# The sample's projections on split weights, with both parts of h in one stationary operand

**Trace summary.** The page is one execution under the profiler, slowest core; times in us unless marked ns, Lnnn a source line. Parts: engine busy times, 40 slices in busy tenths (PEclk is TensorE's granted clock), DMA queues, the critical chain, the costliest instruction groups (busy, mean ns, idle before and its releaser), DMA issues.

```text
span 1331.6 us, 22585 instructions
## 1 busy us (share of the span) xinstructions
PE 1309.2 (98%) x9031; PEld 1209.0 (91%) x9031; DVE 1024.9 (77%) x1670; ACT 571.4 (43%) x976; POOL 102.1 (8%) x85
## 2 busy tenths in 40 slices
PE   6999999999999999999999999999999999999998
PEld 3999999977678999999999999998677799999998
DVE  3499988957676998989969998985776788956532
ACT  5334344334545543434344343432454554434431
POOL 1000000202102200000110000011130130000000
PEclk9999999999999999999999999999999999999999
DMA  9987689736323676779757776985442347655751
GB/s 336 299 266 223 210 236 282 261 112 210 137 95 103 191 231 202 230 218 283 227 155 219 222 221 201 290 261 185 164 166 97 110 131 226 204 144 142 191 157 40
DMA packets 323319, 262.23 MB, mean 197 GB/s; under 512 B 8320, under 2 KB 288464, under 8 KB 322960
## 3 DMA queue, kind: packets, MB, share of 16 engines
q1 hardware_dynamic: 322128, 257.65, 63.3%
q0 software_dynamic: 1088, 3.15, 0.6%
HBM read 256.31 MB, written 4.46 MB: 196 GB/s over the span
## 4 chain that ended last, share of the span: by engine, by line
PE 94%; DVE 2%; SPq 1%; DMA 1%; POOL 1%; DVEq 0%; issue 0%; ACT 0%; ACTq 0%
PE ps L658 24%; PE ps L660 24%; PE ps L659 24%; PE ps L893 4%; PE ps L856 3%; PE ps L898 3%; PE ps L894 3%; PE ps L696 1%; PE ps L823 1%; PE ps L919 1%; PE ps L680 1%; PE ps L774 1%; PE ps L775 1%; PE ps L779 1%; DMA first_raw<-in_w_ada 1%; SPq L547 1%
## 5 line engine op out<-in xcount | busy, mean ns | idle before, releaser
L1475 DVE TENSOR_TENSOR w_lo<-raw,w_hi 128x1024 fp32r<-128x1024 f32 (+1 forms) x304 | 387.0, 1314 | 46.3 <-ACT w_hi L1168 44.9
L658 PE MATMUL ps<-h_hi,w_hi 128*128 128x322 f32 x1344 | 418.7, 312 | 0.0
L660 PE MATMUL ps<-h_hi,w_lo 128*128 128x322 f32 x1344 | 417.1, 310 | 0.0
L659 PE MATMUL ps<-h_lo,w_hi 128*128 128x322 f32 x1344 | 416.3, 310 | 0.0
L1168 ACT ACTIVATE w_hi<-raw 128x1024 fp32r<-128x1024 f32 (+1 forms) x304 | 324.5, 1115 | 201.5 <-PE ps L660 180.9
L658 PEld LDWEIGHTS ps<-h_hi,w_hi 128*128 128x128 f32 x1344 | 253.4, 189 | 3.9 <-issue 3.5
L659 PEld LDWEIGHTS ps<-h_lo,w_hi 128*128 128x128 f32 x1344 | 254.3, 189 | 0.0
L660 PEld LDWEIGHTS ps<-h_hi,w_lo 128*128 128x128 f32 x1344 | 252.5, 188 | 0.0
L1232 ACT ACTIVATE t_buf<-t_buf,shift_w 128x256 f32<-128x256 f32 (+1 forms) x176 | 65.9, 422 | 358.5 <-DVE t_buf L1566 358.5
L658 PE MATMUL ps<-g_hi,w_hi 128*128 128x320 f32 x704 | 218.2, 310 | 0.0
L659 PE MATMUL ps<-g_lo,w_hi 128*128 128x320 f32 x704 | 217.2, 309 | 0.0
(11 more groups left out here) (206 smaller groups left out, 1525.4 us busy)
## 6 DMA issues: line engine op xcount, KB each, us to landing
raw<-in_w_ff_up SPq DMA_DIRECT2D x176, 512.0 KB, 5.2
ada_raw<-in_w_ada SPq DMA_DIRECT2D x134, 512.0 KB, 6.4
raw<-in_w_ff_down SPq DMA_DIRECT2D x64, 704.0 KB, 6.6
raw<-in_w_in SPq DMA_DIRECT2D x48, 512.0 KB, 4.2
raw<-in_w_out SPq DMA_DIRECT2D x16, 512.0 KB, 4.1
first_raw<-in_w_ada SPq DMA_DIRECT2D x10, 512.0 KB, 9.6
tab<-in_tables SPq DMA_DIRECT2D x2, 1160.0 KB, 7.6
arena<-in_cache_k SPq DMA_DIRECT2D x2, 1024.0 KB, 6.9
```

Source lines behind the costliest of these rows:

```text
L658: pe.matmul(out, hi, mhi, start=start, stop=False)
L659: pe.matmul(out, hi, mlo, start=False, stop=False)
L660: return pe.matmul(out, lo, mhi, start=False, stop=stop)
L1475: dve.tensor_tensor(w_lo[s % 2][:, cols], raw[s % 2][:, cols], w_hi[s % 2][:, cols], ALU.subtract)\
```

**Starting point.**

| | us |
|---|---|
| median of 3 runs | 1333.48 (1333.41 to 1335.61) |
| the profiled execution | 1333.39, its span 1331.6 |
| PE (TensorE) busy | 1309.2 (98%) |
| DVE (VectorE) busy | 1024.9 (77%) |
| ACT (ScalarE) busy | 571.4 (43%) |
| PE share of the chain that ended last | 94% |

**Task.**

```python
def _token_mix(h, pos, lambda_init, w_in, w_out, g_qk, w_lambda, g_sub, kv_past, s0):
    B, L, _ = h.shape
    rq, rk, rv, rg, dq, dk, dv = jnp.split(h @ w_in, split_points, axis=-1)
    ...        # rotary, retention, block-causal differential attention
    mix = jnp.concatenate([o_r, o_d.reshape(B, L, DIFF_V_W)], axis=-1) @ w_out
```

**Change tried.**

`h_both` holds for each k block 64 columns of the high part and 64 of the low part of the sample's h. One stationary operand of 128 columns meets `w_hi` and then `w_lo`, 512 columns each. Rows 0 to 63 of the bank then hold the high part's product and rows 64 to 127 the low part's. The halves that must cross are copied by ScalarE to `swapped`, and VectorE adds them to the others in PSUM and writes the result to SBUF. The four matmul pairs of a step stand in two twos, one at each half of the step, and the last come in the second half of the block's second step. TensorE waits for `sample_added` before a block starts in the bank again.

```diff
-            def in_sample(l, i, parts=(0, 1)):
+            def in_sample(l, i, kk):
...
-                wait_apart(pe, raw_landed[s % 2], 32 * nn + 32)
-                for k in range(2 * parts[0], 2 * parts[-1] + 2):
...
-                    for a in range(2):
-                        o = k // 2 * W_STD + k % 2 * 512 + 256 * a
-                        mm = pe.matmul(ps[a * DEC:(a + 1) * DEC, 5 if cb == 1 else 2, 0:256], h_sample[:, 4 * kh + k, :],
-                                       raw[s % 2][:, o:o + 256], start=(kh == 0 and k == 0), stop=(kh == 1 and k == 3))
+                k, bank = 4 * kh + kk, 5 if cb == 1 else 2
+                o = kk // 2 * W_STD + kk % 2 * 512
+                pe.matmul(ps[:, bank, :], h_both[:, k, :], w_hi[s % 2][:, o:o + 512], start=(k == 0), stop=False)
+                mm = pe.matmul(ps[:, bank, :], h_both[:, k, :], w_lo[s % 2][:, o:o + 512], start=False, stop=(k == KB - 1))
+                if k == KB - 1:
+                    mm.then_inc(sample_done, 1)
...
+                if kh == 0 and cb >= 2:
+                    wait_apart(pe, sample_added, l * 6 + (1 if cb == 2 else cb))
                 for hf in range(2):
                     for kk in range(2):
-                        if cb == 0 and 2 * hf + kk >= 2:
-                            in_sample(l, i, (2 * hf + kk - 2,))
-                        elif cb and hf == 0 and kk == 0:
-                            in_sample(l, i)
                         between(4 * i + 2 * hf + kk)
                         if kk == 0:
                             half_ready(l, s, 0, hf)
+                            if cb:
+                                in_sample(l, i, 2 * hf)
+                                in_sample(l, i, 2 * hf + 1)
...
                         if cb == 0:
                             pe.wait_ge(hl_ready, l * 3 * KB + KB + k + 1)
+                            in_sample(l, i, 2 * hf + kk)
...
+                def swap_sample(cb):
+                    bank = 5 if cb == 1 else 2
+                    act.wait_ge(sample_done, l * 6 + cb + 1)
+                    act.wait_ge(sample_added, l * 6 + cb)
+                    act.activation(swapped[0:DEC, :], ps[DEC:P, bank, 0:256], ACT.Copy)
+                    act.activation(swapped[DEC:P, :], ps[0:DEC, bank, 256:512], ACT.Copy).then_inc(sample_swapped, 1)
...
                 copy_turned(l, 7)
-                copy_sample(5, v_nat, copied)
+                swap_sample(2)
                 exps(0)
...
                 copy_probs(2)
-                copy_sample(9, rv_nat, copied)
+                swap_sample(4)
 
                 split(l, S_IN + 10)
                 copy_turned(l, 10)
...
+                    dve.scalar_tensor_tensor(h_both[:, kb, DEC:P], f_buf[:, kb % 2, SEQ:TOK], mod_col(1, 1, 0, kb),
+                                             h_both[:, kb, 0:DEC], ALU.add, ALU.subtract)
                     dve.scalar_tensor_tensor(h_lo[:, kb, 0:SEQ], ...
...
+                def add_sample(cb, dst):
+                    bank = 5 if cb == 1 else 2
+                    dve.wait_ge(sample_swapped, l * 6 + cb + 1)
+                    dve.tensor_tensor(dst[0:DEC, 2, 0:256], ps[0:DEC, bank, 0:256], swapped[0:DEC, :], ALU.add)
+                    dve.tensor_tensor(dst[DEC:P, 2, 0:256], ps[DEC:P, bank, 256:512], swapped[DEC:P, :], ALU.add)\
+                        .then_inc(sample_added, 1)
...
                 rope(3)
                 dve.sem_inc(banks_free, IN - 4)
 
+                add_sample(2, v_nat)
                 combine(0)
...
                 combine(3)
+                add_sample(4, rv_nat)
                 split(l, S_IN + 10)
                 rope_ret(2)
                 maxima(4)
```

More of the change, by code:

```diff
@@ L280, in encoder @@
         gsub_rows = nc.alloc_sbuf_tensor_at("gsub_rows", [P, P], F32, offset=at_rows + 3072)
-        h_sample = nc.alloc_sbuf_tensor_at("h_sample", [P, KB, DEC], F32, offset=at_rows + 3584)
+        h_both = nc.alloc_sbuf_tensor_at("h_both", [P, KB, P], F32R, offset=at_rows + 3584)
         first_raw = [nc.alloc_sbuf_tensor_at(f"first_raw{s}", [P, 1024], F32, offset=at + 12288 + 4096 * s)
@@ L313, in encoder @@
         rqk_raw = arena[:, att_at:att_at + 1536].rearrange("p (a b) -> p a b", a=3)
+        swapped = arena[:, att_at + 1792:att_at + 2048]
         state_out = rqk_nat.rearrange("p a b -> p (a b)")[:, 0:512].rearrange("p (a b) -> p a b", a=2)
@@ L380, in encoder @@
         sample_done = sem("sample_done")
+        sample_swapped, sample_added = sem("sample_swapped"), sem("sample_added")
         ret_first = sem("ret_first")
@@ L519, in load @@
                 for hf, (dst, src) in enumerate(parts):
-                    if S_IN + 2 <= s < S_OUT + 2:
-                        wait_apart(sp, sample_done, 2 * (l * IN + s - 2 - S_IN) + hf + 1)
                     sp.dma_start(raw[s % 2][:, dst[0]:dst[1]].rearrange("p (k c) -> p k c", k=dst[2]), src)\
@@ L839, in turn_nth @@
                     turn(l, n, rqk_nat[:, t, :], ROWS[t])
-            def in_sample(l, i, parts=(0, 1)):
+            def in_sample(l, i, kk):
                 s, cb, kh = S_IN + i, i // 2, i % 2
[L845 to L849, removed]
-                wait_apart(pe, raw_landed[s % 2], 32 * nn + 32)
-                for k in range(2 * parts[0], 2 * parts[-1] + 2):
-                    if cb == 0 and k % 2 == 0:
-                        wait_apart(pe, hh_ready, l * 3 * KB + KB + 4 * kh + k + 2)
-                    for a in range(2):
-                        o = k // 2 * W_STD + k % 2 * 512 + 256 * a
-                        mm = pe.matmul(ps[a * DEC:(a + 1) * DEC, 5 if cb == 1 else 2, 0:256], h_sample[:, 4 * kh + k, :],
-                                       raw[s % 2][:, o:o + 256], start=(kh == 0 and k == 0), stop=(kh == 1 and k == 3))
-                    if k % 2:
-                        mm.then_inc(sample_done, 1)
+                k, bank = 4 * kh + kk, 5 if cb == 1 else 2
[4 more added lines that the diff above has]
+                    mm.then_inc(sample_done, 1)
             def in_step(l, i, between):
@@ L888, in in_step @@
                             if k == 0 and cb == 4:
-                                wait_apart(pe, rqk_copied, l * 3 + t + 2)
+                                wait_apart(pe, rqk_copied, l * 2 + t + 1)
                             elif k == 0 and cb in (3, 5):
-                                wait_apart(pe, copied, l * 9 + (0 if cb == 3 else 3) + t + 2)
+                                wait_apart(pe, copied, l * 7 + (0 if cb == 3 else 2) + t + 1)
                             tok = h_hi[:, k, TILE0[t]:TILE0[t] + P]
@@ L962, in weigh @@
                 if n == 0:
-                    wait_apart(pe, copied, l * 9 + 3)
+                    wait_apart(pe, copied, l * 7 + 2)
+                    wait_apart(pe, sample_added, l * 6 + 3)
                     wait_apart(pe, turn_copied, l * TURNS + 10)
@@ L1004, in retention @@
                 pe.wait_ge(kdec_ready, l + 1)
-                wait_apart(pe, copied, l * 9 + 9)
+                wait_apart(pe, copied, l * 7 + 7)
+                wait_apart(pe, sample_added, l * 6 + 6)
                 wait_apart(pe, ret_decayed, l * 2 + 2)
@@ L1206, in norm_heads @@
                     act.activation(h_hi[:, kb, a0:SEQ], f_buf[:, kb % 2, a0:SEQ], ACT.Identity, bias=mod_col(0, 1, 0, kb))
-                    act.activation(h_sample[:, kb, :], f_buf[:, kb % 2, SEQ:TOK], ACT.Identity, bias=mod_col(1, 1, 0, kb))\
+                    act.activation(h_both[:, kb, 0:DEC], f_buf[:, kb % 2, SEQ:TOK], ACT.Identity, bias=mod_col(1, 1, 0, kb))\
                         .then_inc(hh_ready, 1)
@@ L1357, in copy_out @@
                         act.activation(dst[:, t, :], ps[:, t, :], func).then_inc(done, 1)
-                def copy_sample(i, dst, done, func=ACT.Copy):
-                    act.wait_ge(sample_done, 2 * (l * IN + i + 1))
-                    act.activation(dst[:, 2, 0:256], ps[:, 2, 0:256], func).then_inc(done, 1)
+                def swap_sample(cb):
[4 more added lines that the diff above has]
+                    act.activation(swapped[DEC:P, :], ps[0:DEC, bank, 256:512], ACT.Copy).then_inc(sample_swapped, 1)
                 def head_squares(i, j):
@@ L1366, in head_squares @@
                     if t == 2:
-                        act.wait_ge(sample_done, 2 * (l * IN + i + 1))
+                        act.wait_ge(sample_added, l * 6 + i // 2 + 1)
                     else:
@@ L1371, in head_squares @@
                         act.wait_ge(var_ready, l * 12 + c - 1)
-                    act.activation(nat_b[:, c % 2, 0:COLS[t]], ps[:, i // 2 * 3 + t, 0:COLS[t]], ACT.Square)\
-                        .then_inc(nat_sq, 1)
+                    src = (k_nat, q_nat)[i // 2][:, 2, 0:COLS[2]] if t == 2 else ps[:, i // 2 * 3 + t, :]
+                    act.activation(nat_b[:, c % 2, 0:COLS[t]], src, ACT.Square).then_inc(nat_sq, 1)
                 for i in range(5):
@@ L1378, in _ @@
                             copy_turned(l, n)
```

(27 more changed lines are left out.)

**Outcome.** The edit cost 1.2% of the run time.

The changed kernel takes 1350.91 us (median of 5 runs, 1347.52 to 1351.38) against 1333.64 us for the kernel before: ratio 1.0118, 95% interval 1.0106 to 1.0129, or 17.3 us more. The profiled execution's span is 1349.2 us (1331.6 before).

What follows compares the result with a forecast made beforehand. TensorE bounds the projections (98% busy, 94% of the chain of waits). Sum: 2 x (2.8 + 2.0 + 2.4 + 0.4) - 2 = 13 us, so 1346.5, put at 1345 us as two stops may overlap; range 1337 to 1352.

Steps and rivals of the forecast that it cites:

- The stop at the start of the retention's query and key columns (step 6 of twelve): Step 6 of the projections: TensorE waits for VectorE's add of block 2 behind the queries' whole rotary, 2.8 us per layer.
- The stop at the turned block of step 9: Steps 9 and 10: ScalarE waits for the sample's product before splitting weights and copying turned block 10, 2 us per layer.
- The product with the turned probabilities behind it: The weighing at 391.36: VectorE's maxima and ScalarE's exponentials for the last unit run behind, another 2.4 us per layer.
- Start and end: VectorE makes h_both's low half before h_lo, and the gate's SiLU of the sample now follows: about 0.4 us per layer.
- The slots: TensorE's sample blocks: eight products still make 1.88 us, the 0.07 us gap before may go, 2 us back over 24 steps.
- The forecast's way to the other side: VectorE and ScalarE catch up, stops stay under 0.5 us, operand-shape gaps go: 1330 us; chance of faster 0.07.

Runs made afterwards that it cites:

- three pairs of kernels: Step 2's weight load held, against not: changed kernel 1349.41 against 1350.91; add and swap moved 1334.36 against 1335.99; probabilities' copy first too 1332.24 against 1333.45 us.
- the first pair: Changed kernel with the load of step 2's weights held, against the changed kernel without: 1349.41 against 1350.91 us, ratios to the kernel before 1.0119 against 1.0118.

**Why the prediction was right, and where its sum was not.**

The forecast was 1345 us with a range of 1337 to 1352; the kernel took 1350.9. The main cause was as forecast: TensorE, whose program is the whole path, was stopped twice in each layer because the steps that finish the sample's products (ScalarE's swap of the halves, VectorE's add) stood in the wrong place in these engines' programs. Moving these two alone took the kernel from 1350.9 to 1336.0 us, 14.9 of the 17.3 us that the change had cost.

- **The stop at the start of the retention's query and key columns (step 6 of twelve).** Forecast 2.8 us a layer: TensorE may not start before VectorE has added the values' halves, and that stands behind the queries' whole rotary. Measured 2.78 and 2.9 us. Moved ahead of the last turning it fell to 0.7 us, and ahead of the maxima as well, to nothing. The kernel before, given only the wait for the rotary, took 4.4 us more, of which its two stops of 1.7 us are 3.4.
- **The stop at the turned block of step 9.** Forecast 2 us: ScalarE is held at the swap of the retention values' halves until the sample's last product, and splits the next weights and copies the turned block late. Measured 2.07 us, with ScalarE idle for 7.15 us ahead of the swap. With the swap behind the split and the turned copy the stop was gone, and the kernel gained 10.0 us. The two stops are 4.1 us of it; the low clock and ScalarE's lateness behind them went too, and in part the low clock was missing where the move did nothing.
- **The product with the turned probabilities behind it.** Forecast 2.4 us more, since VectorE's maxima and ScalarE's exponentials run late; the trace shows a wait of 0.7 us. The size was off in form, not in sum: TensorE lost up to 1.7 us on the way there by its lower clock. With dummy products that kept the clock at 1.00 the wait was 2.2 us. ScalarE, with 2.7 us of exponentials ahead of a copy that was ready, set the time in both cases.
- **Start and end, 0.4 us a layer.** About right, all of it at the end: ahead of the retention TensorE waited 0.7 us where it had waited 0.3.
- **The slots.** Forecast: 2 us given back in all, as one gap of 0.07 us at the front of each of 24 blocks. This term was too small: with the waits removed the projections took 122.2 us a layer against 123.9 and 124.4 before, 1.7 to 2.2 us a layer, so 4 us in all. The trace of the kernel before has 14 blocks of the sample's products a layer and not 12, about 0.09 us ahead of each, and about 0.1 us behind the seven that a product of the prompt follows; by estimate from these that is 2 us a layer. The miss was on the side of a faster kernel.
- **What the sum left out.** The forecast took 1.5 us off its sum of 1346.5 because the two stops might overlap; they hardly did, since the two moves alone gained 5.6 and 10.0 us and together 14.9. Two terms are missing. First, the granted clock fell to its lower level (1.2 GHz) for about 3.4 us behind the long stops and at the start of layer 0's projections, five times in the profiled execution's projections. At half speed that is 1.7 us each, 8.5 us in all; but with dummy products in the two long stops, which left two of the five stretches, the kernel gained only 1.6 us, not clear of the spread, because ScalarE's lateness hid most of it. Second, the weights of step 2 went out 8.6 us earlier than before, beside the last rows of `w_ada`: the modulation's waits rose from 0.3 to 1.9 us. Holding that load took 1.2 to 1.6 us off the median in each of three pairs of kernels; no pair alone is clear of the spread, by the ratios to the kernel before the first pair shows nothing, and in one of the three the wait for these rows didn't fall, so this term is likely and not shown beyond doubt.

In the profiled execution layer 1's projections got 7.0 us longer. New stops are 5.7 of it (2.9 + 2.1 + 0.6 + 0.4 ahead of the retention, less 0.3 that vanished) and the low clock up to 3.4 (two stretches at 1.7); the -2.1 that is left fits the 1.7 to 2.2 us of the slots.

The forecast's way to the other side, that the other engines catch up during the stops and all stops stay under 0.5 us, did not come about: an engine that waits for TensorE inside its own program can't catch up. Yet the time it named, 1330 us, is what the same products reach in another order: with the two steps moved, the probabilities' copy ahead of the exponentials, the load held and two short waits trimmed, the kernel took 1330.8 us, 0.31% under the kernel before (interval 0.20 to 0.42%).

The Trainium skill, page "TensorE: Matmul & The Clock Gate", section "What's actually happening", names two states of the clock, 1.2 GHz after idling and 2.4 GHz when busy. The trace agrees: products of 512 columns started 0.43 us apart behind a stop and 0.23 us apart elsewhere, where the trace's granted clock was 0.57 on the mean of 4 us and 1.00.

**What to carry to other kernels.**

When a product's result is finished by other engines before its bank can be used again, cost the handover and not the product: find in each engine's program what stands ahead of the finishing step, and what waits behind it while it waits. Put the finishing step behind work that is ready and ahead of work that nobody needs yet; here that order was worth 15 us and the finishing itself 1 to 2 us. A wait that a change makes needless may still have kept one load off the queues while another was urgent; that this cost 1.2 to 1.6 us here is likely, not shown.

**What the runs showed of the hardware.**

- **A lower clock behind stops, not each time.** Stops of 2.8 and 2.1 us were followed by about 3.4 us at half clock in the changed kernel. In the projections of all traces, single stops of 2.8 to 2.9 us were followed by low clock in five of six cases, of 2.2 us in four of five, of 2.1 us in three of six, and of 1.7 us in neither of two. At the start of layer 0's projections the clock fell even behind two short waits, 0.7 us for rows of `w_ada` and 1.0 us for `h_hi`, in the kernel before with one added wait, and with the same two waits it didn't in the kernel with the late swap. Plain products with unused results, put into the long stops, kept the clock at 1.00 behind them.
- **The same kernel differs by its clock.** The kernel before took 1332.8 to 1334.5 us in the 30 of its 67 executions beside the experiments whose mean granted clock was 1.000, and 1334.1 to 1338.0 us in the 20 with 0.997 or less. The changed kernel with both moves took 1333.5 and 1333.7 us in its two executions at 1.000. So the 1.4 us between these two kernels may be the clock's.
- **Two narrow plain fp32 products in the time of one.** The sample's eight plain products of 256 columns (64 columns of stationary operand each, in turn to the lower and the upper half of a bank) took 1.88 us, 0.235 us each. Twenty plain products of 128 columns with a full operand took 4.5 us, 0.22 us each. In the kernel before, full plain products of 320 columns (two records each) took 0.54 us, the same per column as those of 128. So the narrow ones went through nearly twice as fast per column, and that is why full fp32r products with both parts of h in one operand could gain no more than the gaps. The Trainium skill, page "TensorEngine Tiling (Array Packing)", section "Overview", has this as independent tiles of the array, up to two times for a dimension of 64 or less; the two numbers agree with a factor near two. Its section "Tiling Modes" says that a change of tiling mode drains the engine. The gap at the front of a narrow block, 0.54 us from the last pair's start where 0.46 is usual, agrees with that, but no run here took the drain apart, and the gap behind such a block (0.34 us for a product that usually takes 0.23) can't be told from the one that follows a full plain product (0.32 us).
